# Closing the attention units on VectorE instead of GpSimd

**Profile.** How to read it: one execution, slowest core, us unless ns; L and a number is a source line. 1 busy time by engine, 2 the same in 40 slices (tenths; PEclk the granted TensorE clock), 3 DMA queues, 4 the chain that set the end, 5 groups by cost and what they waited for, 6 DMA issues and landing times.

```text
span 889.6 us, 18046 instructions; the slowest of 8 cores (881.1 to 889.6 us)
## 1 busy us (share of the span) xinstructions
PE 778.8 (88%) x6216; PEld 421.6 (47%) x6216; DVE 448.1 (50%) x721; ACT 517.2 (58%) x621; POOL 244.4 (27%) x343
## 2 busy tenths in 40 slices
PE   2779999999899899999999997988899999995763
PEld 1334444575555455555454554544455455542321
DVE  2445444332337554556478474354544554453676
ACT  3324427886656677576455567856676777763031
POOL 2446542321000332310334523030404040402220
PEclk9999999999999999999999999999899999998887
DMA  8662345431610200220001355112211122122222
GB/s 211 150 143 87 91 108 121 108 82 25 104 41 1 48 2 1 96 49 1 1 1 24 61 84 128 29 24 60 96 49 25 60 63 94 25 60 60 95 40 103
DMA packets 46839, 58.97 MB, mean 66 GB/s; under 512 B 35488, under 2 KB 35616, under 8 KB 45472
## 3 DMA queue, kind: packets, MB, share of 16 engines
q1 hardware_dynamic: 43728, 43.14, 16.9%
q0 software_dynamic: 2880, 14.16, 9.5%
q10 hardware_dynamic: 144, 0.52, 0.2%
HBM read 55.19 MB, written 8.39 MB: 71 GB/s over the span
## 4 chain that ended last, share of the span: by engine, by line
PE 65%; DVE 12%; issue 8%; DMA 5%; POOL 5%; ACT 4%; DVEq 0%; SPq 0%; ACTq 0%; POOLq 0%
PE psR L822 20%; PE psA L958 14%; PE psS L929 9%; PE psS L822 6%; PE psR L1016 4%; PE psR L827 3%; DMA ZONE<-x 3%; ACT ZONE L1402 2%; DMA ZONE<-w_in 1%; DVE HT L1323 1%; DVE ZONE L1181 1%; PE psR L1026 1%; DVE HT L1317 1%; PE psS L925 1%; DVE ZONE L1048 1%
## 5 line engine op out<-in xcount | busy, mean ns | idle before, releaser
L1402 ACT ACTIVATE ZONE<-psS,bias 128x1024 bf16<-128x1024 f32 (+3 forms) x340 | 326.9, 1007 | 132.1 <-PE psS L929 111.2
L958 PE MATMUL psA<-VA,ZONE 128*128 128x129 bf16 x3034 | 221.6, 223 | 10.6 <-DVE ZONE L1192 4.5
L958 PEld LDWEIGHTS psA<-VA,ZONE 128*128 128x128 bf16 x3034 | 193.2, 99 | 69.3 <-issue 25.9
L929 PE MATMUL psS<-QT,KT 64*128 64x512 bf16 (+3 forms) x858 | 135.0, 363 | 9.6 <-ACT ZONE L1402 7.4
L822 PE MATMUL psR<-HT,WB 128*128 128x512 bf16 x536 | 127.5, 381 | 3.7 <-DVE SGA L1220 2.8
L822 PEld LDWEIGHTS psR<-HT,WB 128*128 128x128 bf16 x536 | 47.4, 98 | 73.3 <-issue 25.6
L1402 ACT ACTIVATE ZONE<-psS,bias_own 128x1024 bf16<-128x1024 f32 (+3 forms) x69 | 65.5, 999 | 21.6 <-PE psS L929 15.6
L1550 POOL TENSOR_SCALAR v<-ss 128x1 f32<-128x1 f32 x32 | 7.2, 224 | 210.5 <-DVE QT L1299 80.5
L929 PEld LDWEIGHTS psS<-QT,KT 64*128 64x128 bf16 x858 | 33.7, 94 | 61.8 <-issue 40.3
L1493 POOL TENSOR_SCALAR c<-rs,neglam 128x4 f32<-128x4 f32 x16 | 7.0, 437 | 194.3 <-DVE rs L1209 194.3
L1016 PE MATMUL psR<-HT 128*128 128x512 bf16 x192 | 49.5, 384 | 4.4 <-DVE HT L1317 3.8
(11 more groups left out here) (187 smaller groups left out, 1011.8 us busy)
## 6 DMA issues: line engine op xcount, KB each, us to landing
ZONE<-x SPq DMA_DIRECT2D x32, 512.0 KB, 4.5
y<-HT SPq DMA_DIRECT2D x16, 512.0 KB, 2.6
WB<-w_in POOLq DMA_DIRECT2D x6, 1024.0 KB, 10.1
KT<-x SPq DMA_DIRECT2D x8, 512.0 KB, 3.6
VA<-x SPq DMA_DIRECT2D x8, 512.0 KB, 3.7
HT<-w_g POOLq DMA_DIRECT2D x1, 2048.0 KB, 15.4
ZONE<-w_in POOLq DMA_DIRECT2D x1, 1024.0 KB, 13.1
MIXC<-w_in POOLq DMA_DIRECT2D x1, 1024.0 KB, 15.8
```

The costliest lines, as they stand in the source:

```text
L929: ins = pe.matmul(m.psS[b][:, j * 512 + s0 * 128:j * 512 + s1 * 128], lhsT=m.KT[64 * j:64 * j + 64, h, kt * 128:(kt + 1) * 128], rhs=m.QT[ ...
L958: ins = pe.matmul(m.psA[bk][:, col * 129:col * 129 + 129], lhsT=m.ET[e][:, j * 512 + sb * 128:j * 512 + (sb + 1) * 128], rhs=m.VA[:, t["h" ...
L1402: act.activation(out=dst.rearrange("p (j q) -> p j q", j=2)[:, :, s0:s1], in_=scores, func=AF.Exp, bias=bias, scale=1.0).then_inc(sem["exp ...
```

**Timings so far.**

| quantity | value |
|---|---|
| time, median of 3 | 889.1 us |
| time of the profiled execution | 890.6 us |
| its span on core 0, the slowest | 889.6 us |
| spans of the 8 cores | 881.1 to 889.6 us |
| TensorE matmul busy | 778.8 us (88%) |
| VectorE busy | 448.1 us (50%) |
| ScalarE busy | 517.2 us (58%) |
| GpSimd busy | 244.4 us (27%) |
| chain that ended last | TensorE 65%, VectorE 12%, issue 8%, DMA 5%, GpSimd 5%, ScalarE 4% |

**Computes.**

```python
# D_MODEL 1024, BATCH 4, SEQ 4096, 4 attention heads, EPS 1e-6
h = rmsnorm(x, mix_norm_g)
q, k, v, g_attn, cb, cc, ch, g_conv = split(h @ w_in)          # 8 x 512 columns
lam = exp(sum(lambda_q1 * lambda_k1)) - exp(sum(lambda_q2 * lambda_k2)) + lambda_init
# differential attention, per head: two score maps with an ALiBi bias, values 128 wide
probs = softmax(q1 @ k1.T * scale + bias) - lam * softmax(q2 @ k2.T * scale + bias)
o = probs @ v
o_attn = rmsnorm(o, subln_g) * (1 - lambda_init) * silu(g_attn)
o_conv = cb * depthwise_conv3(cc * ch, conv_w) * silu(g_conv)
x = x + concat([o_attn, o_conv]) @ w_out
x = x + sigmoid(rmsnorm(x, ple_norm_g) @ w_ple_gate) * (p @ w_ple_proj)
return rmsnorm(x, final_norm_g)
```

**Modification.** All elementwise steps of a close move from GpSimd to VectorE; GpSimd keeps the power (o_rstd). The product with the second map's factor and the sum become one instruction for each of four 128-column tiles; the square and its row sum likewise, with an accumulating output, and the separate reduction o_ss is gone. The steps are spread over rounds 0 to 2 after the unit's end instead of 0 to 3, and the transpose is offered to the plan after 3 rounds instead of 5.

```diff
-LENGTH = {"xn": 1.3, "merge": 1.3, "recip": 0.2, "o_ss": 0.7, ...
+LENGTH = {"xn": 1.3, "merge": 1.3, "recip": 0.2, "o_a": 0.7, "o_b": 1.1, "o_sq": 1.1, "on": 0.7, ...
...
     def close(u):
         waiting[u] = (True, o_t, (u,), ())
-        p.later(0, ("o_c2", u), ("o_a", u))
-        p.later(1, ("o_b", u), ("o_sum", u))
-        p.later(2, ("o_sq", u))
-        p.later(3, ("o_ss", u), ("o_eps", u), ("o_rstd", u), ("on", u))
-        p.later(5, lambda: turns.insert(begun(), waiting[u]))
+        p.later(0, ("o_c2", u), ("o_a", u), ("o_b", u))
+        p.later(1, ("o_sq", u), ("o_eps", u), ("o_rstd", u))
+        p.later(2, ("on", u))
+        p.later(3, lambda: turns.insert(begun(), waiting[u]))
...
-        elif kind == "o_ss":                    # VectorE
-            dve.tensor_reduce(out=m.ssq[key % 2][:], in_=m.ON, axis=AX.X, op=ALU.add)
+        elif kind == "o_c2":                    # VectorE, all of these
+            dve.tensor_scalar(out=c2, in0=rs[:, 4:8], scalar1=m.neglam[:], scalar2=None, op0=ALU.mult)
+        elif kind == "o_a":
+            dve.tensor_tensor(out=m.OT, in0=OACC[:, 0:4, 0:128], in1=rs[:, 0:4] broadcast, op=ALU.mult)
+        elif kind == "o_b":
+            for sb in range(4):
+                dve.scalar_tensor_tensor(out=m.OT[:, sb, :], in0=OACC[:, 4 + sb, 0:128], scalar=c2[:, sb:sb + 1],
+                                         in1=m.OT[:, sb, :], op0=ALU.mult, op1=ALU.add)
+        elif kind == "o_sq":
+            for sb in range(4):
+                dve.scalar_tensor_tensor(out=m.ON[:, sb, :], in0=m.OT[:, sb, :], scalar=1.0 / 128.0, in1=m.OT[:, sb, :],
+                                         op0=ALU.mult, op1=ALU.mult, accum_out=ssq[:, sb:sb + 1])
+        elif kind == "o_eps":
+            dve.tensor_scalar(out=vsq, in0=ssq, scalar1=EPS, scalar2=None, op0=ALU.add)
+        elif kind == "on":
+            dve.tensor_tensor(out=m.ON, in0=m.OT, in1=rsd broadcast, op=ALU.mult)
...
         elif kind == "o_c2": ...                # GpSimd: o_c2, o_a, o_b (product), o_sum, o_sq, o_eps and on
-            pool.tensor_tensor(out=m.ON, in0=OACC[:, 4:8, 0:128], in1=c2 broadcast, op=ALU.mult)   # o_b
-            pool.tensor_tensor(out=m.OT, in0=m.OT, in1=m.ON, op=ALU.add)                           # o_sum
-            pool.tensor_tensor(out=m.ON, in0=m.OT, in1=m.OT, op=ALU.mult)                          # o_sq
...
         elif kind == "o_rstd":                  # GpSimd, as before
             pool.tensor_tensor(out=rsd, in0=vsq, in1=mhalf broadcast, op=ALU.pow)
```

More of the change, by code:

```diff
@@ L105 @@
            "h": "u", "g": "g_raw", "b": "gb", "o_t": "mix_a", "y": "x1", "y_last": "x1_last", "pg": "tanh_pg", "pp": "gated"}
-LENGTH = {"xn": 1.3, "merge": 1.3, "recip": 0.2, "o_ss": 0.7, "conv_0": 0.5, "conv_1": 0.8, "conv_2": 0.8, "mix_c": 0.7, "x1n": 1.3,
+LENGTH = {"xn": 1.3, "merge": 1.3, "recip": 0.2, "o_a": 0.7, "o_b": 1.1, "o_sq": 1.1, "on": 0.7, "conv_0": 0.5, "conv_1": 0.8, "conv_2": 0.8, "mix_c": 0.7, "x1n": 1.3,
           "x2": 1.3, "out": 1.3, "halo_cols": 0.1, "bias": 0.3, "evac": 0.5, "va": 0.65, "c_raw": 0.65, "u": 0.65,
@@ L1209, in vector_program @@
             dve.reciprocal(out=m.rs[key % 2][:], in_=m.OACC[key % 2][:, :, 128]).then_inc(sem["recip"], 1)
-        elif kind == "o_ss":
-            dve.wait_ge(*done("o_sq", key))
-            dve.tensor_reduce(out=m.ssq[key % 2][:], in_=m.ON, axis=AX.X, op=ALU.add).then_inc(sem["o_ss"], 1)
+        elif kind == "o_c2":
+            dve.wait_ge(*done("recip", key))
+            dve.tensor_scalar(out=m.c2[key % 2][:], in0=m.rs[key % 2][:, 4:8], scalar1=m.neglam[:], scalar2=None,
+                              op0=ALU.mult).then_inc(sem["o_c2"], 1)
+        elif kind == "o_a":
+            if key:
+                dve.wait_ge(*done("o_t", key - 1))
+            dve.tensor_tensor(out=m.OT, in0=m.OACC[key % 2][:, 0:4, 0:128],
+                              in1=m.rs[key % 2][:, 0:4].unsqueeze(2).to_broadcast([128, 4, 128]), op=ALU.mult).then_inc(sem["o_a"], 1)
+        elif kind == "o_b":
+            dve.wait_ge(*done("o_c2", key))
+            dve.wait_ge(*done("o_a", key))
+            for sb in range(4):
+                ins = dve.scalar_tensor_tensor(out=m.OT[:, sb, :], in0=m.OACC[key % 2][:, 4 + sb, 0:128], scalar=m.c2[key % 2][:, sb:sb + 1],
+                                               in1=m.OT[:, sb, :], op0=ALU.mult, op1=ALU.add)
+            ins.then_inc(sem["o_b"], 1)
+        elif kind == "o_sq":
+            dve.wait_ge(*done("o_b", key))
+            for sb in range(4):
+                ins = dve.scalar_tensor_tensor(out=m.ON[:, sb, :], in0=m.OT[:, sb, :], scalar=1.0 / 128.0, in1=m.OT[:, sb, :], op0=ALU.mult,
+                                               op1=ALU.mult, accum_out=m.ssq[key % 2][:, sb:sb + 1])
+            ins.then_inc(sem["o_sq"], 1)
+        elif kind == "o_eps":
+            dve.wait_ge(*done("o_sq", key))
+            dve.tensor_scalar(out=m.vsq[key % 2][:], in0=m.ssq[key % 2][:], scalar1=EPS, scalar2=None,
+                              op0=ALU.add).then_inc(sem["o_eps"], 1)
+        elif kind == "on":
+            dve.wait_ge(*done("o_rstd", key))
+            dve.tensor_tensor(out=m.ON, in0=m.OT, in1=m.rsd[key % 2][:].unsqueeze(2).to_broadcast([128, 4, 128]),
+                              op=ALU.mult).then_inc(sem["on"], 1)
         elif kind == "mix_a":
@@ L1487, in pool_program @@
             pool.tensor_tensor(out=m.SQB[square_slot(block, h, j)], in0=dst, in1=dst, op=ALU.mult).then_inc(sem["kq_sq"], 1)
[L1489 to L1519, removed]
         elif kind == "o_rstd":
@@ L1524, in pool_program @@
                                op=ALU.pow).then_inc(sem["o_rstd"], 1)
[L1526 to L1529, removed]
         elif kind == "load_wout":
```

**Outcome.** The kernel now needs 2.2% more time.

The kernel became slower: 908.1 us against 888.8 us, a ratio of 1.0215 (95% interval 1.0187 to 1.0243). The figures here leave out runs in which the clock of a whole die had fallen.

What follows compares the result with a forecast made beforehand. The prediction saw the last unit's close, 10.7 us through GpSimd, as the sure bound. From 888.8 us, 3 to 4 off the end and 2 to 4 in the middle, against 2 for VectorE, gave 884.5 us, 8 in 10 between 879 and 891.

Steps and rivals of the forecast that it cites:

- The last close gets 3 to 4 us shorter: Last unit, reciprocals to transposes: closing on VectorE takes 6.7 to 7.6 us instead of 10.7, so 3 to 4 come off.
- the four combined products: Last close on VectorE: four instructions estimated at 0.34 us each, 1.4 us together, from rows of like shape.
- the four squares: Last close on VectorE: four squares with the accumulator read, 0.34 + 0.08 us each, 1.7 us together.
- The power: Last close: the step that stays on GpSimd, estimated at 1.1 to 2.0 us.
- the handovers: Last close: passing work between engines, put at about 0.7 us.
- A close hides behind TensorE, and transposes that come two rounds earlier are no cost: Before the last unit: TensorE is nearly full (103 of 110 us), closes hide behind it; transposes come two rounds earlier.
- Two microseconds for VectorE's added work: All units: VectorE gets 4.1 us more each, some 65 in all; mostly it fits, so 2 us is charged.
- The waits of VectorE for GpSimd in the middle go, worth 2 to 4 us: Middle units: VectorE's reduction waited 16.3 us in all for GpSimd's square; removing these waits gains perhaps 2 to 4 us.
- The strongest way to the other side: Where filler fills every round, 15 closes each delay emptying psR or accumulators about 1 us: 898 us; chance of slower 0.16.

**Why the prediction was wrong.**

Forecast: 884.5 us, faster. Measured: 908.1 us, slower by 2.15%. **The main cause is the order of the plan, not VectorE's load.** At the first four units, in whose rounds VectorE also handles gate blocks, the plan put square, power and normalisation together into the round just ahead of the transposes that need them. TensorE stood 18.7 us at these transposes, against 3.1 us before: 12.7 us for the normalised result ON at three of the units, and 6.0 us at the first one for VectorE's copy out of psR, the one PSUM bank that transposes and filler share. The four units took 21.0 us longer. With the same work still on VectorE, but at these units the normalisation at least a round behind the power and the transposes offered two rounds behind that, the kernel took 887.7 us, faster than before (ratio 0.9971).

- *The last close gets 3 to 4 us shorter.* Right, and a little more: from the last reciprocals to the last transposes it took 5.6 us instead of 10.7. With the last unit alone on VectorE the kernel kept this, at a ratio of 0.9943. The small instructions had been priced too high: the four combined products took 1.14 us together, not 1.4, and the four squares about 1.0, not 1.7, because successive ones overlap (squares of 0.29 us start 0.22 us apart). The power took 1.0 us and not 1.1 to 2.0; the handovers, put at 0.7 us without a row, came to 0.8.

- *A close hides behind TensorE, and transposes that come two rounds earlier are no cost.* This is the step that failed. A close is hidden only while it ends before its transposes' turn; the change took away two rounds of room, and the account of VectorE's time pushed the close back over the rest. The kernel before with nothing changed but the offers of these four units, two rounds earlier and the closes still on GpSimd, took 906.7 us: 17.3 of the 21.0 us at these units. The warning stood in the trace of before: at unit 0, the one of these four units with a single round of room, TensorE waited 3.1 us for GpSimd's ON. Room is not the whole of it: three later units of the changed kernel have a single round too and wait 0.97 us at most, with the normalisation a round or two behind the power. With the room alone given back to three of the four units (897.2 us) their waits for ON went and shorter ones for psR came; with room and distance both it was 887.7 us; the distance alone was not tried.

- *Two microseconds for VectorE's added work.* Right in size for the units after the fourth, whose intervals grew by 1.7 us in all (by 0.2 us in the run with the first four units on GpSimd); between 420 and 530 us VectorE's 12 us more took next to nothing from TensorE (103.0 against 103.5 us). But it depends on the order. With the first four transposes offered late and nothing else mended the kernel took 897.2 us: VectorE's list keeps its order, so its 1.3 us of standing for GpSimd's power and the normalisation behind it held up the emptying of psR: the bank was full at 333.35 us, and the copy began at 335.55 us. With closes bunched, because the account did not count them, it took 917.1 us. The Trainium skill, "PSUM — Partial Sum Buffer", section "Engine vs sequencer instructions", says that VectorE's queue is strictly first in, first out; the trace agrees, with that copy starting only as the write of ON ends (at 334.94 + 0.69 = 335.63 us, an overlap of 0.08 us).

- *The waits of VectorE for GpSimd in the middle go, worth 2 to 4 us.* Not seen: with the first four units on GpSimd as before and the rest as changed, 885.6 us, the gain is about the end's 5 us, and the intervals behind the fourth unit are no shorter (386.8 against 386.6).

- *The strongest way to the other side: each of 15 closes holds up the emptying of PSUM by 1 us, 898 us.* The right side, and half of the mechanism, but spread where it is not: four closes lost 4 to 6 us each, most of it at the transposes, and the others next to nothing.

Each stall also costs more than its length. The granted clock was 0.62 on average in the 3 us behind the wait of 4.26 us, so for most of them at the lower of its two levels (1.2 and 2.4 GHz): 16 products of 1.07 us took 1.72, the scores of 0.61 us took 1.03, and the 8 projections behind them 2.39 instead of 1.90, about 1.5 us more in all. That stays the likely reason why a unit with a wait of 4.2 to 4.3 us lost more than 5; it was not tried apart.

**What to carry to other kernels.**

Work that is hidden stays hidden only as long as its result is ready by the turn of its consumer, so before a consumer is moved earlier, the room between producer and consumer is measured for each unit, in the rounds where the producer's engine is fullest. On an engine that works in order, a step that waits for another engine's answer belongs a round behind the question, with something useful between. A consumer's turn is better tied to the step that feeds it than to a count of rounds, since whatever delays the one then delays the other.

**What the runs showed of the hardware.**

GpSimd's work had been slowing VectorE. Before, the gate multiplication on VectorE (both inputs in SBUF, 128x512) took a mean of 876 ns; after, 692 ns. The two lines, before and after, with the shortest, the median and the longest in ns:

```profile
L1160 DVE SCALAR_TENSOR_TENSOR SGA<-ZONE x16: 691/708/1546, 295.6 to 385.6; 128x512 bf16<-128x512 f32 x16
L1159 DVE SCALAR_TENSOR_TENSOR SGA<-ZONE x16: 681/692/694, 296.2 to 400.8; 128x512 bf16<-128x512 f32 x16
```

Of the 16 before, the seven beside which GpSimd did nothing took 691 to 693 ns, and the eight that overlapped its work by more than 0.01 us took 724 to 1,546. The copy out of psR, which reads PSUM, took 690 ns with GpSimd at work beside it and 691 without. One multiplication that overlaps GpSimd's normalisation in the kernel before:

```profile
331.74 1.04 POOL L1528 TENSOR_TENSOR ZONE<-ZONE,rsd 128x512 f32<-128x512 f32 x1
...
332.04 1.28 DVE L1160 SCALAR_TENSOR_TENSOR SGA<-ZONE 128x512 bf16<-128x512 f32 x1 [0.88 <-ACT ZONE L1383]
```

VectorE's instruction took 0.59 us longer than one without GpSimd beside it, and ended 0.54 us after GpSimd's had. This is part of why moving the closes raised VectorE's busy time by 2.2 us for each unit and not by the 4.1 us forecast; most of the rest is that the small instructions overlap. The Trainium skill, "SBUF — State Buffer", section "Who interferes with whom", says that a VectorE instruction with two SBUF inputs and a GpSimd instruction that reads SBUF exclude each other; the trace agrees, as far as these numbers go, and no run tried it apart.
